# Three banks for the GLA values, one for the scores, and four sets of sums of squares

**Trace summary.** The page is one execution under the profiler, slowest core; times in us unless marked ns, Lnnn a source line. Parts: engine busy times, 40 slices in busy tenths (PEclk is TensorE's granted clock), DMA queues, the critical chain, the costliest instruction groups (busy, mean ns, idle before and its releaser), DMA issues.

```text
span 770.3 us, 12019 instructions; the slowest of 8 cores (764.3 to 770.3 us)
## 1 busy us (share of the span) xinstructions
PE 718.6 (93%) x3704; PEld 344.2 (45%) x3704; DVE 391.1 (51%) x632; ACT 435.6 (57%) x768; POOL 60.0 (8%) x153
## 2 busy tenths in 40 slices
PE   4789989989989999999989999899999999999996
PEld 2544444444444444433334555444444444444442
DVE  5666644655355222366646888633222243333676
ACT  6587578888898788666655666532222111111544
POOL 4212010000000000000002333310000000000000
PEclk9999999999999999999999999999999999999999
DMA  7886081000000000600072343589320200000696
GB/s 159 229 194 117 10 127 21 1 15 1 1 15 1 1 1 1 109 1 0 1 117 42 76 70 77 96 155 193 78 55 0 55 1 1 1 0 1 210 305 250
DMA packets 37759, 53.71 MB, mean 70 GB/s; under 512 B 27569, under 2 KB 28081, under 8 KB 35650
## 3 DMA queue, kind: packets, MB, share of 16 engines
q1 hardware_dynamic: 34386, 33.48, 16.5%
q0 software_dynamic: 3312, 19.47, 15.0%
HBM read 56.28 MB, written 8.39 MB: 84 GB/s over the span
## 4 chain that ended last, share of the span: by engine, by line
PE 70%; DVE 9%; issue 7%; DMA 6%; ACT 6%; POOL 1%; DVEq 0%; SPq 0%; ACTq 0%; POOLq 0%
PE psum L989 14%; PE psum L915 7%; PE psum L999 7%; PE psum L984 7%; PE psum L885 6%; PE psum L903 5%; PE psum L818 5%; PE psum L931 4%; DMA arena<-x 4%; PE psum L978 4%; DMA arena<-arena 2%; DVE arena L1437 2%; PE psum L922 2%; PE psum L781 2%; ACT arena L1101 2%
## 5 line engine op out<-in xcount | busy, mean ns | idle before, releaser
L1101 ACT ACTIVATE arena<-psum 128x1024 bf16<-128x1024 f32 (+1 forms) x160 | 146.1, 934 | 30.5 <-PE psum L885 16.3
L1184 ACT ACTIVATE arena<-psum 128x512 f32<-128x512 f32 x64 | 38.2, 597 | 155.3 <-PE psum L989 155.3
L989 PE MATMUL psum<-arena 128*128 128x512 bf16 x512 | 120.9, 379 | 0.0
L885 PE MATMUL psum<-arena 96*128 96x512 bf16 (+1 forms) x320 | 89.1, 347 | 2.8 <-ACT arena L1101 2.0
L931 PE MATMUL psum<-arena 128*128 128x512 bf16 x384 | 90.2, 384 | 1.3 <-ACT arena L1157 1.3
L903 PE MATMUL psum<-arena 128*128 128x512 bf16 (+1 forms) x320 | 84.7, 346 | 5.5 <-DVE arena L1372 5.5
L989 PEld LDWEIGHTS psum<-arena 128*128 128x128 bf16 x512 | 50.0, 98 | 60.7 <-issue 0.5
L818 PE MATMUL psum<-arena 128*128 128x512 bf16 x256 | 74.0, 378 | 0.4 <-ACT arena L1020 0.2
L984 PE MATMUL psum<-arena 128*128 128x512 bf16 x256 | 60.5, 379 | 0.0
L915 PE MATMUL psum<-arena 128*128 128x512 bf16 x256 | 58.2, 380 | 0.4 <-DVE arena L1309 0.4
L1477 DVE SCALAR_TENSOR_TENSOR arena<-arena,psum 128x512 bf16<-128x512 f32 x32 | 22.0, 687 | 70.8 <-ACT arena L1184 70.8
(11 more groups left out here) (148 smaller groups left out, 999.1 us busy)
## 6 DMA issues: line engine op xcount, KB each, us to landing
arena<-x SPq DMA_DIRECT2D x32, 512.0 KB, 6.5
arena<-w_blocks POOLq DMA_DIRECT2D x16, 1024.0 KB, 11.1
out<-arena SPq DMA_DIRECT2D x15, 512.0 KB, 4.4
arena<-w_cq POOLq DMA_DIRECT2D x3, 256.0 KB, 11.2
arena<-arena SPq DMA_DIRECT2D x12, 64.0 KB, 2.3
arena<-w_uq POOLq DMA_DIRECT2D x1, 576.0 KB, 8.0
arena<-w_ckv POOLq DMA_DIRECT2D x1, 512.0 KB, 18.0
arena<-w_ukv POOLq DMA_DIRECT2D x1, 512.0 KB, 12.3
```

Source lines behind the costliest of these rows:

```text
L885: mm = engine.matmul(bank(b + m)[:, n0:512], lhsT=Kall[0:96, i, kt * 128:(kt + 1) * 128], rhs=Qall[0:96, i, c * 512 + n0:(c + 1) * 512], s ...
L989: mm = engine.matmul(bank(b), lhsT=wg[:, kc, cols], rhs=hT[:, kc, sl], start=(kc == 0), stop=(kc == 7))
L1101: engine.activation(out=PT[u % NPT][:, :, n0:512], in_=bank2(b)[:, :, n0:512], func=AF.Exp, scale=SCALE).then_inc(B.drained[b], 1)
L1184: engine.activation(out=yt[n % 2], in_=bank(b), func=AF.Tanh, scale=0.5).then_inc(B.drained[b], 1)
```

**Timings so far.**

- time before, median of 3: 772.11 us (771.88 to 772.59)
- the profiled execution: time, span of its slowest core: 771.94 us, 770.3 us
- granted TensorE clock, mean of that core: 0.994
- busy: TensorE, VectorE, ScalarE, GpSimd: 93%, 51%, 57%, 8%
- 440 to 460 us: TensorE, VectorE, ScalarE, GpSimd: 18.88, 17.16, 12.98, 6.16 of 20 us
- 480 to 500 us: TensorE, VectorE, ScalarE, GpSimd: 16.69, 13.07, 10.65, 7.08 of 20 us
- 520 to 540 us: TensorE, VectorE, ScalarE, GpSimd: 20.00, 6.79, 4.78, 0.00 of 20 us

**Reference program.**

```python
def block(x):                                   # one decoder layer, two parallel branches
    h = rmsnorm(x, g_in)
    c_q, c_kv, k_r, z_mla, q_g, k_g, v_g, a_lr, z_gla, gate_mla, gate_gla = split(h @ w_in)
    y_mla = (mla_attention(...) * silu(z_mla)) @ w_proj_mla        # first branch
    log_a = log_sigmoid(a_lr @ w_gla_gate + b_gla_gate) / 16
    o_gla = gla_chunked(q_g, k_g, v_g, log_a)                      # second branch, 4 heads
    o_gla = rmsnorm(o_gla, g_gla)                                  # per head, 256 values
    y_gla = (o_gla * silu(z_gla)) @ w_proj_gla
    merged = sigmoid(gate_mla) * y_mla + sigmoid(gate_gla) * y_gla
    return rmsnorm(x + merged @ w_out, g_final)

# gla_chunked, for each chunk and head:
#   attn  = (q_in @ k_in.T) * causal            "scores"
#   o     = attn @ v + q_in @ state             "values"
#   state = dec * state + k_st.T @ v
```

**Patch.** Scores of all units go through bank 0. The freed bank 2 joins 3 and 4, so that the values use three banks in turn. The sums of squares get four small buffers in place of two; ScalarE, before it squares the values of unit u, waits for the normalization of unit u-4 in place of u-2. The order of the work on every engine stays as it is.

```diff
-    ss4 = [A.tile(F32, 6) for _ in range(2)]
+    ss4 = [A.tile(F32, 6) for _ in range(4)]
...
         elif st[0] == "st0":
-            B.take(("A", st[1]), (0, 2)[st[1] % 2])
+            B.take(("A", st[1]), 0)
         elif st[0] == "st1":
-            B.take(("o", st[1]), 3 + st[1] % 2)
+            B.take(("o", st[1]), 2 + st[1] % 3)
...
         for u in range(2 * NT):
-            ss = ss4[u % 2]
+            ss = ss4[u % 4]
...
                 b = filled(("o", u))
-                if u >= 2:
-                    evacuated(("o", u - 2))
+                if u >= 4:
+                    evacuated(("o", u - 4))
...
-                    engine.activation(out=junk2[l], in_=bank(b)[:, l * 256:(l + 1) * 256], func=AF.Square, accum_out=ss4[u % 2][:, l:l + 1]).then_inc(a_oss, 1)
+                    engine.activation(out=junk2[l], in_=bank(b)[:, l * 256:(l + 1) * 256], func=AF.Square, accum_out=ss4[u % 4][:, l:l + 1]).then_inc(a_oss, 1)
...
-                TT(out=r3(ogn[t % 2][:, 512 * p:512 * (p + 1)], 2), in0=r3(bank(b), 2), in1=ss4[u % 2][:, 4:6].unsqueeze(2).to_broadcast([128, 2, 256]), op=ALU.mult).then_inc(B.drained[b], 1)
+                TT(out=r3(ogn[t % 2][:, 512 * p:512 * (p + 1)], 2), in0=r3(bank(b), 2), in1=ss4[u % 4][:, 4:6].unsqueeze(2).to_broadcast([128, 2, 256]), op=ALU.mult).then_inc(B.drained[b], 1)
```

**Estimate beforehand.** The prediction took the loop through state update, copy, squares, GpSimd and normalization, 5.54 us for two steps, as the bound; 0.9 us steady, 0.7 us end and 0.3 us first steps gave about 1.9 us, so 770.2 us, range 767.3 to 772.2.

**Effect.** New time over old: 0.9964, so close to no change.

The changed kernel took 769.36 us (median; 768.45 to 770.27) against 772.11 us before, a ratio of 0.9964 with a 95% interval of 0.995 to 0.9978: 2.8 us faster.

What follows compares the result with a forecast made beforehand.

Steps and rivals of the forecast that it cites:

- The main cause: GLA stage: a third value bank takes away TensorE's wait for the normalization on L1446, 15 times, 6.4 us in all.
- Two extra sets are worth nothing: Sums of squares: the two added buffers gain nothing, since ScalarE waits for the state, not for them.
- a loop through GpSimd: GLA stage: update, copy, squares, GpSimd, normalization, update two units later; 5.54 us for two steps, a limit the change leaves alone.
- The single score bank as the danger: Strongest way to slower: 32 score pairs each waiting 0.1 us for the previous unit's mask, about 775 us; slower 0.07.
- The sum: Whole gain in the GLA stage: 0.9 us steady, 0.7 us at the end, some 0.3 us first steps; about 1.9 us.
- The first steps: Start of the GLA stage: some 0.3 us may be gained there.
- in every second step: GLA stage: TensorE waits in every second step for the normalization to release the values' bank, 15 times, 6.4 us.
- the ceiling: GLA stage: the 6.4 us of TensorE waits for the values' bank as the most that can be gained.
- The steady part: Ten two-step periods, 422.81 to 479.15: 5.63 us each against a 5.54 us loop, 0.09 us a period, 0.9 us in all.
- The two handoffs: In the loop's first leg, copy through GpSimd: estimated at 0.1 and 0.15 us, bringing 2.54 us to 2.8 us.
- The end: End of the GLA stage: the last values go once their scores are masked, an estimated 0.7 us earlier.
- From the stage to the end: Behind the GLA stage: TensorE, busy without gaps, passes the stage's gain of about 1.9 us on to the end.

**Why the prediction was right, and where its sum was off.**

**The main cause.** The third bank for the values took away TensorE's wait for the normalization to release a bank, and that is the whole gain of 2.8 us (772.1 to 769.4). In the kernel before, the values of every unit from 3 to 31 started 0.15 us after the end of the normalization that frees their bank, on all eight cores; in the changed kernel they started 1.0 us or more after it. The bank split alone, with two sets of sums as before, took 769.4 us; the single score bank alone, with two value banks, took 772.5 us, a ratio of 1.0001 (0.9989 to 1.0012).

**Two extra sets are worth nothing: right.** Without them the kernel took the same 769.4 us. ScalarE squares a unit behind its state update on L1437, and VectorE has normalized the unit two before by then.

**Most of the 6.4 us of waits can't be had, because a loop through GpSimd sets the pace: right, and shown.** The prediction put that loop (state update, bf16 copy, squares, GpSimd, normalization, next update but one) at 5.54 us for two steps, against 5.63 us before. In the changed kernel it runs at 5.48 us. Leaving out one of GpSimd's two operations, 0.34 us in each turn, took the loop to 5.12 us, the kernel to 766.1 us, and the stretch from the values of unit 2 to those of unit 31 from 80.7 to 77.4 us. The waits moved rather than ended: TensorE's 6.4 us for the value bank became 5.0 us for the mask of the scores, and VectorE's waits for GpSimd rose from 3.0 to 7.3 us.

**The single score bank as the danger: it didn't come.** TensorE does wait at it, 3.8 us in 10 times, but a shorter GpSimd leg lowers that wait to 2.4 us, so the mask is late because VectorE is. Alone, the single bank changed nothing.

**The sum was too small.** The prediction put 0.3 us on the first steps, 0.9 us on ten steady periods of two steps (units 6 to 26) and 0.7 us on the end, 1.9 us in all. Measured on core 0 from the first values of unit 2, with the cuts at the state updates of units 6 and 26:

| part of the stage, core 0 | predicted | measured |
|---|---|---|
| values of unit 2 to the update of unit 6: 12.15 to 11.09 us | 0.3 | 1.06 |
| units 6 to 26, ten periods: 56.36 to 54.88 us | 0.9 | 1.48 |
| unit 26 to the last values: 15.19 to 14.75 us | 0.7 | 0.44 |
| sum | 1.9 | 2.98 |

On the eight cores the three gains are 1.06 to 1.07, 1.41 to 1.54 and 0.42 to 0.44 us. So two terms were too small and one was too large; that the errors partly cancel is luck.

**The first steps** are the term that was off by most. Up to unit 6 the gating on L1455 is not yet in VectorE's list, the GpSimd loop has slack, and TensorE goes at its own 2.49 us a step once a bank is free. Before, the two value banks held it from unit 2 on, at 2.77 us a step. Two starts of values and the next normalization in the chain of the kernel before (start us, us, what):

```profile
417.23 0.27 PE psum L956
...
420.00 0.27 PE psum L956
...
421.97 0.70 DVE arena L1446
422.67 0.14 issue
```

The prediction gave no working for its 0.3 us; from 410 to 425 us the profile lists one wait of 0.2 us for the bank. But a wait that ends as the engine arrives, or that falls in the 0.1 to 0.2 us between two matmuls, still sets the pace. The kernel before was in fact bound by the bank in every step: from unit 8 to unit 26 mostly 2.68 us in one, 2.90 us in the next, in which GpSimd was late too. The prediction's "in every second step" named only the waits long enough to be listed, and 6.4 us was not the ceiling that it was called: from unit 2 to unit 26 the kernel before took 67.4 us, and 24 steps at 2.49 us would take 59.8 us, an estimate of 7.6 us for the waits of that part alone.

**The steady part.** The forecast of 0.09 us a period compared a loop of 5.54 us with an average of 5.63 us before; measured are 5.49 and 5.64 us, 0.15 us a period. The loop's operations were read rightly (2.54 us on ScalarE and GpSimd, 2.74 us on VectorE, measured 2.54 and 2.73 us). The two handoffs, estimated at 0.1 and 0.15 us, took 0.10 and 0.11 us, and the rest is rounding; times ten, that is the 0.6 us by which the term was short. From unit 9 to unit 25 the changed kernel takes 5.48 us in each of eight periods. Before, six of these took 5.58 us and two about 5.86 us. In one of the two GpSimd paused for 0.44 us between its two operations, for 0.15 us elsewhere; the same pause stands in the changed kernel, where its period is still 5.48 us, since that normalization has slack with a third bank. In the other, ScalarE started the copy of unit 22 0.37 us after its update, for 0.09 us elsewhere, on all eight cores; the changed kernel has no such delay there, and why it came stays open.

**The end.** The mechanism was right: the last values no longer wait for a normalization. They start 0.36 us after the end of their mask, where before they started 0.78 us after it. The prediction let them go as soon as the mask was done and took the whole normalization, 0.7 us, as gained.

**From the stage to the end: right.** The stage passes on what it gains. From the first matmul of the last values to the end of the execution are 274.8 us in the kernel before and in the changed one. The 3.0 us of the stage and the 2.8 us of the whole time lie within the measurement's interval (1.7 to 3.9 us).

**What the normalization one step later taught.** Put a step later, with three banks, to span the GpSimd loop over three steps, it took 769.2 us, no better. Each unit then holds its bank a step longer, and the bank loop closes again at 2.68 us for a step, with the values 0.15 us behind a normalization each time. What a bank buys is the distance between the values and the normalization; spent on the order, it isn't there for TensorE.

**What to carry to other kernels.**

When a buffer's wait is taken away, look for the next loop through the same engines and price it by the operations and handoffs around it, for each of them the time of one turn over the steps that it spans; the gain is the difference of the periods, 5.64 us less 5.49 us here, times ten, and not the recorded 6.4 us of waits. Price the start of a stage by itself, since loops that need all parts of the step aren't closed there yet: it gave 1.06 us here in four steps. The Trainium skill, Perfetto Trace Analysis, section Optimization Strategy, says that a gap repeating on the engine that should be saturated can mean too little SBUF or PSUM; the trace agrees (a 0.4 us gap on average, 15 times, gone with a third bank). It adds that the gap that took its place, 3.8 us at the score bank, fell to 2.4 us with no bank added, when an operation on GpSimd was left out.

**What the runs showed of the hardware.**

GpSimd's small first operation got slower without being touched. Groups by line, 405 to 505 us of the kernel before and 400 to 502 us of the changed one (line engine op out<-in xcount | busy us, mean ns | idle before and its releaser):

```profile
L722 POOL TENSOR_SCALAR arena<-arena 128x2 f32<-128x2 f32 x32 | 6.1, 191 | 73.1 <-ACT arena L1178 73.1
```

```profile
L722 POOL TENSOR_SCALAR arena<-arena 128x2 f32<-128x2 f32 x32 | 10.8, 338 | 64.4 <-ACT arena L1178 64.4
```

The timeline of the changed kernel, where it is slow and where it isn't:

```profile
449.85 0.86 DVE L1437 SCALAR_TENSOR_TENSOR arena<-arena,psum 128x256 f32<-128x256 f32 x2
...
450.23 0.19 POOL L722 TENSOR_SCALAR arena<-arena 128x2 f32<-128x2 f32 x1 [1.84 <-ACT arena L1178]
...
452.31 0.69 DVE L1416 TENSOR_TENSOR arena<-arena 128x512 bf16<-128x512 bf16 x1
452.32 0.72 POOL L722 TENSOR_SCALAR arena<-arena 128x2 f32<-128x2 f32 x1 [1.06 <-ACT arena L1178]
...
453.19 0.69 POOL L724 TENSOR_TENSOR arena<-arena 128x2 f32<-128x2 f32 x1
```

In ten units L722 now starts while VectorE scales keys on L1416, which reads two operands from SBUF, and each time its record ends 0.05 us after L1416 does (453.04 and 453.00 us here, rounded): eight that start with L1416 take 0.72 us, and two that start 0.3 us into it take 0.41 to 0.43 us. The starts say the same: L724 starts 0.87 us after L722 here (453.19 us), and 0.34 us after it where L722 isn't held (450.57 us). Beside L1437, which takes one of its two tensors from PSUM, it keeps its 0.19 us. In the kernel before, L722 and L1416 never overlapped in this stage. The Trainium skill, SBUF — State Buffer, section Who interferes with whom, says that a VectorE instruction with two SBUF inputs contends with a GpSimd instruction that reads SBUF; the trace agrees, 0.72 us against 0.19 us. In this turn it cost nothing: the held unit's factors were ready at 453.88 us, and VectorE, busy with the state update, took them up at 454.05 us.
